# Row norms of two tiles in a feed-forward stage: the squares added up on POOL in float32, with one matmul for the sum

### What does this kernel compute?

```python
def rmsnorm(x, g):
    xf = x.astype(jnp.float32)
    y = xf * lax.rsqrt(jnp.mean(xf * xf, axis=-1, keepdims=True) + EPS)
    return (y * g.astype(jnp.float32)).astype(x.dtype)
...
        x = x + jnp.einsum('bshe,hed->bsd', att, w_xo[l])

        hf = rmsnorm(x, norm_ffn_g[l])
        u = jnp.square(jax.nn.relu(jnp.einsum('bsd,df->bsf', hf, w_ff1[l])))
        x = x + jnp.einsum('bsf,fd->bsd', u, w_ff2[l])
    return rmsnorm(x, final_norm_g)
```

### Which lines change?

For F2 and F3, POOL squares each piece in float32 and adds the eight squares up in float32; only the last add writes bfloat16, and TensorE adds that over the channels with one matmul. The steps are woven with the squares of u, one piece after each of them: a phase of POOL has eight squares of u, eight squares for the norm and seven adds. The single matmul stands behind the second ff2 group of the phase, and DVE's multiplications stand, two at a time, behind the residual adds 2 to 5.

```diff
--- before.py
+++ after.py
@@ -224,6 +224,7 @@
         s_sq0a = sem("sq_first_act")
         s_sq0d = sem("sq_first_dve")
         s_sqz = sem("sq_act")
+        s_acc = sem("sq_sum")
         s_sum = sem("norm_sum")
         s_nln = sem("norm_ln")
         s_rs = sem("norm_rs")
@@ -353,6 +354,12 @@
                     pe.wait_ge(s_sq, sq_n(n, kc))
                 pe.matmul(bank[nb(n)][:, 0:w], ones[:], sq_at(n, kc)[:, 0:w], start=(kc == 0), stop=(kc == 7)).then_inc(s_sum, 1)
 
+            def sums_one(n):
+
+                need_hT(nb_before(n))
+                pe.wait_ge(s_sq, sq_n(n, 7))
+                pe.matmul(bank[nb(n)], ones[:], sq[0], start=True, stop=True).then_inc(s_sum, 8)
+
             def proj(key, name, read, w, c0, src):
                 b = take(key, name, read)
                 for kc in range(8):
@@ -779,11 +786,11 @@
                 if c < 15:
                     for fc in range(8):
                         ff1(c + 1, fc, "F")
-                        if c < 2:
-                            sums(f"F{c + 2}", fc)
                 if c < 15:
                     for dc in range(8):
                         ff2(c, dc)
+                        if c < 2 and dc == 1:
+                            sums_one(f"F{c + 2}")
                         if c > 12 and dc < 4:
                             sums(f"Z{c - 13}", 2 * dc)
                             sums(f"Z{c - 13}", 2 * dc + 1)
@@ -1635,11 +1642,11 @@
                 v.tensor_tensor(xa, xa, bank[b].rearrange("p (k t) -> p k t", k=2), ALU.add).then_inc(s_res, 1)
 
             for c in range(16):
-                if c < 2:
-                    norm_f(c + 2)
                 if c < 15:
                     for dc in range(8):
                         resid(("ff2", c, dc), xt[:, XSLOT[XT[c % 4]]], dc)
+                        if c < 2 and 2 <= dc < 6:
+                            norm_f(c + 2, (2 * dc - 4, 2 * dc - 3))
                         if c > 12 and dc == 4:
                             final(c - 13)
             for d2 in range(4):
@@ -1671,6 +1678,32 @@
                     else:
                         p.wait_ge(s_sum, i - 7)
                     p.tensor_tensor(sq_at(n, kc)[:, 0:w], src[:, kc, :], src[:, kc, :], ALU.mult).then_inc(s_sq, 1)
+
+            acc_steps = [0]
+
+            def squares_sum(n, src, ready, kcs):
+
+                acc, sqf = Lb[:, 0], Lb[:, 1]
+
+                def step(out, a, b, op):
+                    if acc_steps[0]:
+                        p.wait_ge(s_acc, acc_steps[0])
+                    acc_steps[0] += 1
+                    p.tensor_tensor(out, a, b, op).then_inc(s_acc, 1)
+
+                for kc in kcs:
+                    ready(kc)
+                    if kc == 0:
+                        p.wait_ge(s_sq, sq_n(n, 7) - 8)
+                        step(acc, src[:, 0, :], src[:, 0, :], ALU.mult)
+                        continue
+                    step(sqf, src[:, kc, :], src[:, kc, :], ALU.mult)
+                    if kc < 7:
+                        step(acc, acc, sqf, ALU.add)
+                    else:
+                        p.wait_ge(s_acc, acc_steps[0])
+                        p.wait_ge(s_sum, 8 * NI[n])
+                        p.tensor_tensor(sq[0], acc, sqf, ALU.add).then_inc(s_sq, 8)
 
             def loaded(slot, nth):
                 def ready(kc):
@@ -1844,8 +1877,8 @@
             load_ff(6)
 
 
-            def square_u(c):
-                for fc in range(8):
+            def square_u(c, fcs=range(8)):
+                for fc in fcs:
                     i = 8 * c + fc
                     p.wait_ge(s_relu, i + 1)
                     if c >= 2 and fc == 0:
@@ -1858,9 +1891,10 @@
             for i in (7, 8, 9):
                 load_ff(i)
             for c in range(15):
-                if c < 2:
-                    squares(f"F{c + 2}", xa(c + 2), after_att(c + 2))
-                square_u(c + 1)
+                for fc in range(8):
+                    square_u(c + 1, (fc,))
+                    if c < 2:
+                        squares_sum(f"F{c + 2}", xa(c + 2), after_att(c + 2), (fc,))
                 if c == 3:
                     wait_full(("ff1", 3, 7))
                     wait_full(("ff2", 3, 7))
```

### Where does the old version spend its time?

How to read it: one execution, slowest core, us unless ns; L and a number is a source line. 1 busy time by engine, 2 the same in 40 slices (tenths; PEclk the granted TensorE clock), 3 DMA queues, 4 the chain that set the end, 5 groups by cost and what they waited for, 6 DMA issues and landing times.

```text
span 1085.5 us, 17617 instructions; the slowest of 8 cores (1079.6 to 1085.5 us)
## 1 busy us (share of the span) xinstructions
PE 975.6 (90%) x4872; PEld 460.9 (42%) x4872; DVE 447.3 (41%) x720; ACT 389.7 (36%) x748; POOL 410.3 (38%) x427
## 2 busy tenths in 40 slices
PE   4787786889999896789999999999999999999995
PEld 1233552444444443334444444444444444444443
DVE  3656526534846639453445313411122222222345
ACT  3555433545446362454556221111111111111342
POOL 1635126547274672403122575333223322322210
PEclk9898898999999998799999999999999999999998
DMA  8999650183130132004201660004400400000114
GB/s 195 235 205 194 112 78 1 77 191 54 59 98 2 37 120 40 2 1 110 47 1 26 131 117 1 1 1 74 82 2 1 78 1 1 1 1 2 78 78 156
DMA packets 17319, 72.96 MB, mean 67 GB/s; under 512 B 2640, under 2 KB 4816, under 8 KB 13136
## 3 DMA queue, kind: packets, MB, share of 16 engines
q0 software_dynamic: 5184, 32.70, 18.0%
q1 hardware_dynamic: 12048, 39.13, 11.3%
HBM read 89.85 MB, written 14.68 MB: 96 GB/s over the span
## 4 chain that ended last, share of the span: by engine, by line
PE 74%; DVE 8%; issue 6%; DMA 5%; ACT 4%; POOL 2%; DVEq 0%; ACTq 0%; SPq 0%; POOLq 0%
PE psum L359 29%; PE psum L746 19%; PE psum L682 4%; PE psum L700 3%; PE psum L374 3%; PE psum L354 3%; PE psum L602 3%; DVE sb_scr L1214 2%; PE psum L524 2%; PE psum L801 2%; PE psum L475 2%; DMA sb_wreg<-w_out 1%; PE psum L413 1%; DMA sb_wreg<-w_in 1%; DVE sb_xt L1382 1%
## 5 line engine op out<-in xcount | busy, mean ns | idle before, releaser
L359 PE MATMUL psum<-sb_scr,sb_wreg 128*128 128x512 bf16 x1264 | 295.9, 388 | 13.6 <-DVE sb_scr L1214 4.0
L1382 DVE TENSOR_TENSOR sb_xt<-sb_xt,psum 128x512 f32<-128x512 f32 x184 | 124.0, 685 | 330.0 <-PE psum L746 284.4
L1854 POOL TENSOR_TENSOR sb_scr<-sb_scr 128x512 bf16<-128x512 f32 x128 | 132.4, 1040 | 243.3 <-ACT sb_scr L1168 243.3
L1168 ACT ACTIVATE sb_scr<-psum 128x512 f32<-128x512 f32 x128 | 76.4, 597 | 349.5 <-PE psum L359 328.3
L1673 POOL TENSOR_TENSOR sb_scr<-sb_xt 128x512 bf16<-128x512 f32 (+1 forms) x124 | 130.0, 1067 | 189.0 <-PE psum L354 157.1
L359 PEld LDWEIGHTS psum<-sb_scr,sb_wreg 128*128 128x128 bf16 x1264 | 124.2, 99 | 168.8 <-issue 30.4
L746 PE MATMUL psum<-sb_scr,sb_wreg 128*128 128x512 bf16 x736 | 162.6, 379 | 0.2
L1214 DVE SCALAR_TENSOR_TENSOR sb_scr<-sb_xt,sb_gains,psum 128x512 bf16<-128x512 f32 x128 | 87.0, 742 | 66.9 <-ACT psum L840 66.9
L746 PEld LDWEIGHTS psum<-sb_scr,sb_wreg 128*128 128x128 bf16 x736 | 72.0, 98 | 87.3 <-issue 1.7
L354 PE MATMUL psum<-sb_scr,sb_ones 128*128 128x512 bf16 (+1 forms) x160 | 58.5, 410 | 31.1 <-POOL sb_scr L1673 15.9
L682 PE MATMUL psum<-sb_wreg,sb_scr 128*128 128x512 bf16 x256 | 63.9, 407 | 6.4 <-DVE sb_scr L1214 6.3
(11 more groups left out here) (150 smaller groups left out, 1074.7 us busy)
## 6 DMA issues: line engine op xcount, KB each, us to landing
sb_wreg<-w_ff POOLq DMA_DIRECT2D x12, 1024.0 KB, 13.1
sb_xt<-xp SPq DMA_DIRECT2D x16, 512.0 KB, 9.3
sb_xt<-x SPq DMA_DIRECT2D x16, 512.0 KB, 14.2
y<-sb_xt SPq DMA_DIRECT2D x16, 512.0 KB, 2.8
sb_scr<-w_ff POOLq DMA_DIRECT2D x4, 1024.0 KB, 14.4
sb_wreg<-w_in POOLq DMA_DIRECT2D x3, 1024.0 KB, 28.4
sb_wreg<-w_in POOLq DMA_DIRECT2D x4, 512.0 KB, 9.8
sb_wreg<-w_xk POOLq DMA_DIRECT2D x2, 1024.0 KB, 19.0
```

The costliest lines, as they stand in the source:

```text
L359: ins = pe.matmul(bank[b], w[:, kc, c0:c0 + 128], src[:, kc, :], start=(kc == 0), stop=(kc == 7))
L1168: a.activation(out=rtmp[i % 3], in_=bank[b], func=AF.Relu).then_inc(s_relu, 1)
L1382: v.tensor_tensor(x[:, dc, :], x[:, dc, :], bank[b], ALU.add).then_inc(s_res, 1)
L1854: p.tensor_tensor(uT[c % 2][:, fc, :], r, r, ALU.mult).then_inc(s_u, 1)
```

### How long did it take before?

| what | value |
|---|---|
| time, median of 3 runs | 1087.3 us (1085.41 to 1131.56) |
| time of the profiled execution | 1087.18 us |
| its span on the slowest core | 1085.5 us (cores: 1079.6 to 1085.5) |
| TensorE (PE) busy | 975.6 us, 90% of the span |
| DVE busy | 447.3 us, 41% |
| ACT busy | 389.7 us, 36% |
| POOL busy | 410.3 us, 38% |
| chain that ended last, by engine | PE 74%, DVE 8%, issue 6%, DMA 5%, ACT 4%, POOL 2% |
| all sums of squares on TensorE (line 354) | 160 matmuls, 31.1 us idle before them, of it 15.9 us for POOL's squares |

### What happened to the run time?

The kernel now needs 2.2% more time.

The changed kernel takes 1111.68 us (median of 4 runs, 1110.62 to 1113.05). The kernel before took 1089.3 us beside it (median of 4 runs, 1085.41 to 1131.56); the ratio is 1.0217, 95% interval 1.0193 to 1.0241. A few runs of any kernel here are some per cent slower than its others (in this comparison the one of 1131.56 us); they count in the medians and the numbers of runs given, but not in ratios and intervals. So the change makes the kernel slower; whether by more than 2% the interval leaves open. The other three runs of the kernel before average 1088.0 us, 23.7 us less than with the change; against 19 later runs of it (median 1091.02 us) the change costs 20.7 us. The predicted range (1098 to 1111) ends just under the measured time.

The account below looks back on a forecast made before the run. The prediction took TensorE to bound the kernel where the change acts. Its terms, 2 x 9.3 + 2 x 1.7 - 1.7 - 3.1, gave a loss of 17.2 us and a forecast of 1105 us, between 1098 and 1111.

Parts of the forecast that it names:

- two waits in front of the single sum: In each of the two phases TensorE reaches the sum near 645.4, POOL ends near 654.7: about 9.3 us each.
- lower clock behind them: Right behind each wait, eight matmuls take 3.57 us in place of 1.89 us: about 1.7 us more per wait.
- the one wait for POOL that goes: In the first phase, TensorE's wait for POOL's first square of tile 2's norm disappears: 1.69 us saved.
- sums that go: 14 of the 16 one-row sums leave TensorE at 0.22 us each: 3.1 us saved.
- the price of an add on POOL: In POOL's chain, a float32 add of about this size was to take 1.05 us.
- the length of POOL's chain: One phase of POOL, from relu's end at 630.2 to near 654.7: about 24.5 us.
- The 0.1 us for the step from it to the add: On POOL, each of seven adds waits some 0.1 us for the square just before it.
- a group of eight matmuls was put at 1.78 us: On TensorE, at this price seven ff1 and two ff2 groups ahead of the single sum take 16.0 us.
- the second phase would repeat the first: The second phase has the same order, POOL starting on u after its first relu: again about 9.3 us wait.
- the norm fits under the six ff2 groups: Behind the single sum, the norm itself fits under the six ff2 groups that follow.
- The prediction's way to end slower by over 2%: Each of 15 new POOL steps takes 0.15 us more, each wait grows 2.3 us: about 1109.5 us; chance 0.25.

### Why was the prediction wrong?

The main cause of the measured time: in each of the two phases TensorE stands for 11.4 us in front of the single sum, until POOL has ended a chain of 23 steps that can only start behind the phase's first relu and takes 25.9 us. With the woven order alone undone, and the same work on every engine, the kernel took 1095.07 us (ratio 1.0033) in place of 1111.68 us (ratio 1.0217).

The prediction had this mechanism, its place and its direction, and one term too small. It foretold a loss of 17.2 us; the terms as the traces show them, on the slowest core of each profiled execution:

| term | foretold, us | measured, us |
|---|---|---|
| two waits in front of the single sum | 18.6 | 11.40 + 11.45 = 22.85 |
| lower clock behind them | 3.4 | 2.13 + 1.73 = 3.86 |
| the one wait for POOL that goes | -1.7 | -1.69 |
| sums that go | -3.1 | 16 x 0.216 less 2 x 0.38: -2.7 |
| a pause of TensorE in the ff2 groups that goes | not named | 2 x -0.25: -0.5 |
| sum | 17.2 | 21.8 |

The 0.216 us of a sum is the 1.943 us from one ff1 group to the next with a sum between them, less the 1.727 us without. The pause stands in the kernel before ahead of the seventh ff2 group of each of the two phases. That group writes the bank of the first one, which DVE's first residual add empties; it stood behind DVE's eight multiplications and ran from 654.75 to 655.44, and TensorE went on at 655.69, 0.25 us late. The two phases of these two cores differ by 21.8 us, as the table's sum.

- The step that failed is the price of an add on POOL, and with it the length of POOL's chain: "So one phase of POOL takes 8 x 1.0 + 15 x 1.05, and some 0.1 us at each of seven adds", 24.5 us. The chain took 25.9 us. It takes 3.41 us a round, not the 3.2 us of that sum: the add took 1.26 us where the prediction had priced it at 1.05 us, by a row of POOL's adds whose two operands are one buffer shifted by four elements. The same profile had rows near the right price, given in the last section: the same line with a shift of eight elements, and a difference of two buffers, at 1.27 us each. The square ahead of the add was priced rightly (1.05 us foretold, 1.04 us measured). The 0.1 us for the step from it to the add stood on no row; it took 0.15 us.
- TensorE came to the sum some 0.45 us earlier than foretold: a group of eight matmuls was put at 1.78 us, from a row of 64 whose 14.22 us hold the pause of 0.25 us and the last matmul's tail, and takes 1.73 us (13.82 us for eight groups). POOL started 0.14 us after relu's end, and the sum 0.14 us after the last add. Together with the chain's 1.4 us this makes the 2.1 us by which each wait is longer than foretold (11.4 against 9.3).
- That the second phase would repeat the first was right: 11.45 against 11.40 us. It is the weave that makes it so. With POOL's chain ahead of the squares of u, the second phase had no wait at all and took 27.84 us, against 29.60 us in the kernel before; that 1.76 us is what the seven sums (1.5 us) and the pause (0.25 us) are worth in a phase where the wait is gone.
- That the norm fits under the six ff2 groups was right: DVE ended 0.80 us before TensorE needed it. With DVE's multiplications put back ahead of the residual adds, the two phases took 42.02 and 41.53 us, as with the change.
- The clock's price was about right for its size (1.7 foretold, 2.1 and 1.7 us measured). It was taken from a wait of 3.96 us, and the runs bear out that it hardly grows with the wait: with six of the seven adds left out it was 1.5 us behind a wait of 2.96 us, and 1.7 us behind one of 3.02 us.
- The prediction's way to end slower by over 2% was new steps that take 0.15 us longer than their rows, and that was the right thing (the round's 0.21 us over its two new steps is 0.1 us each). The chance of 0.25 for it was low for a forecast of 1105 us that lay only 4 us under that bound, with an uncertain chain that enters twice; whether the change costs over 2% the interval of 1.0193 to 1.0241 leaves open.
- Not all of the miss is the mechanism. The forecast stood on 1087.3 us for the kernel before, and 1087.3 + 21.8 would be 1109.1 us. The other 2.6 us lie outside the two phases: in the profiled execution with the change the first of them began 3.3 us later than in the one of the kernel before (its first relu at 632.85 against 629.56 us), with the same work ahead of it, and the kernel before itself took 1091.02 us (median) in 19 later runs. What makes that earlier part vary was not traced.

### What carries over to other kernels?

When work moves from the engine that bounds the kernel to one that has idle time, ask when its result is ready, not how busy the engine is: POOL was busy for 38% of the span before and after, and still the bounding engine stood 23 us for it. Weaving a long chain into a stream that the bounding engine paces ties the chain's start to that engine: woven, POOL began the second phase 2.8 us behind TensorE's first group of it, with the same steps unwoven 7.8 us ahead, and there the wait was gone. Price a chain by an operation with the same kind of operands (the row taken here was the cheapest of POOL's adds of that size, 1.05 us where others took 1.27 us), and with the hand-over from step to step, since each error is multiplied by the number of steps.

### What did the runs show of the hardware?

- On POOL a tensor_tensor over 128 x 512 float32 took 1.04 us where both operands are the same tile (a square) and 1.26 us where they are two tiles (the adds, both with float32 and with bfloat16 output, with DVE idle as well as busy). The kernel before has a group of the same kind, a difference of two buffers at line 1761, with a median of 1.27 us. But two tiles are not the whole of it: sums of one buffer with itself shifted by 1, 2 or 4 elements (line 1751, 527 to 521 elements) took 1.05 to 1.06 us in the median, and those shifted by 8 elements (513) took 1.27 us in three of four, the fourth 1.88 us. What decides was not tried. The Trainium skill, "GPSIMD Engine Reference", section Elementwise — side-by-side cycle accounting, has one figure for the operation, 4497 ns for a tensor_tensor add of 2048 float32 elements; a quarter of that, 1.12 us as an estimate, lies between the 1.04 and the 1.26 us that the traces show, and the measured ones decide.
- POOL's steps followed each other every 1.00 us where they were independent (eight squares of u in 8.02 us), and a step that waits for the one just before it started 0.15 us after that one's end.
- With six of the seven adds left out TensorE waited only 2.96 us, and behind that wait its granted clock was 0.57 on average over 4 us. The loss of 1.5 us there, and of 1.7 us behind a wait of 3.02 us, was nearly that behind waits of 11.4 us (2.1 and 1.7 us).

POOL's groups of the kernel before by shape, for the first of these points (count, busy us, mean ns, idle before); one long instruction lifts the mean of each:

```profile
L1761 POOL TENSOR_TENSOR sb_scr<-sb_scr 128x512 bf16<-128x512 f32 x16 | 20.5, 1283 | 2.4
L1751 POOL TENSOR_TENSOR sb_scr<-sb_scr 128x513 f32<-128x513 f32 x4 | 5.7, 1423 | 0.6
```
